# Keeping the v weights for two stages, moving the gelu-times-gate product to GpSimd, and a rescheduled last stage

### What is the reference?

```python
z = rms_norm(x) @ w_in                       # layer A, 1024 -> 3 x 2048
u, v, g = split(z, 3);  u = gelu(u);  v = layer_norm(gelu(v))
s = einsum('gts,bnsgc->bntgc', tril(w_s), v) + b_s      # per chunk of 128 positions
x1 = x + (u * s * silu(g)) @ w_out

xb, g = split(rms_norm(x1) @ b_w_in, 2)      # layer B, 1024 -> 2 x 1536
xc = conv_b + sum_k conv_w[k] * shift(xb, k) # causal, 4 taps
r, i = sigmoid(heads(xc) @ Wa + ba), sigmoid(heads(xc) @ Wx + bx)
a = exp(-8 * r * softplus(-lam));  b = sqrt(1 - a*a) * (i * xc)
h = scan(h = a*h + b);  x2 = x1 + (h * silu(g)) @ b_w_out
out = rms_norm(x2) * norm_f_w
```

### What does the change do?

The four v weight chunks of stage 0 get buffers of their own (over the not yet used B input weights and B's y tile) and serve stage 1 too, so that staging carries only u, g and output weights in those stages. The next block's x loads wait until the v units of the stage are done. In the u/g slots the product of gelu(u) and the gate moves from DVE to GpSimd, without its factor 0.5, which goes into the layer norm's weight and bias; the gating sum and its product come one slot later. B's tiles stand in other slots; for the first three blocks the square of the decay is a second exponential on ACT, not a product on GpSimd; x tiles use one PSUM bank there, and the other units seven. In the last stage, block 3's x1 stays in SBUF (no spill, no read back), its scaled copy goes to another buffer, block 2's output product comes first, and the first 6 of 12 channels of block 3's output product are summed ahead of the last ones. The diff, cut to its core:

```diff
-X_K = (7, 10, 13, 16, 18, 20, 22, 24, 26, 28, 30, 32)
+X_K = (7, 9, 11, 13, 15, 18, 21, 24, 27, 30, 33, 35)
+X_K_LAST = (7, 9, 11, 13, 15, 17, 19, 22, 25, 27, 29, 31)
 ALONE = 3 * NCB
...
-    return SLOTS * (m // NCB + 1) + X_K[m % NCB]
+        return TAIL + m - ALONE
+    return SLOTS * (m // NCB + 1) + (X_K_LAST if m // NCB == 2 else X_K)[m % NCB]
...
-SQ_AT = by_slot((x_slot(m + 2 - m % 3) + 1 if m >= ALONE else x_slot(m | 1) + 4, m) for m in range(NB))
-SCAN_AT = tile_slots(4, 5)
-Y_AT = tile_slots(5, 6)
+SQ_AT = by_slot((x_slot(m + 2 - m % 3) + 1 if m >= ALONE else x_slot(m | 1) + 3, m) for m in range(NB))
+SCAN_AT = tile_slots(4, 4)
+Y_AT = tile_slots(5, 5)
...
-OB_AT = by_slot((SLOTS * (tb + 2) + OB_K[i], (tb, i)) for tb in range(3) for i in range(8))
...
+def ob_slot(tb, i):
+    return SLOTS * (tb + 2) + (OB_K[i] if tb < 2 else i // 2)
...
+HALF = 6
+PART_AT = by_slot((TAIL + (10, 11, 12, 12, 13, 13, 14, 14)[i], i) for i in range(8))
...
+NSQ_AT = norm_slots((25, 26, 27, 28), (0, 0, 1, 1), (-4, -3, 0, 0))
+NSC_AT = norm_slots((30, 30, 31, 31), (3, 3, 4, 4), (-2, -2, 0, 0))
+NT_AT = norm_slots((32, 32, 33, 33), (5, 5, 6, 6), (0, 0, 1, 1))
...
     out = []
     for s in range(4):
-        out += [("V", s, 0), ("V", s, 1), ("V", s, 2)]
         if s >= 2:
-            out += [("oB", s - 2, 0), ("oB", s - 2, 1)]
-        out.append(("V", s, 3))
-        if s >= 2:
-            out += [("oB", s - 2, 2), ("oB", s - 2, 3)]
+            out += [("V", s, 0), ("V", s, 1), ("V", s, 2), ("oB", s - 2, 0), ("oB", s - 2, 1), ("V", s, 3),
+                    ("oB", s - 2, 2), ("oB", s - 2, 3)]
         out += [("UG", s, i) for i in range(8)]
         out += [("O", s, i) for i in range(4)]
     out += [("oB", 2, i) for i in range(4)]
...
+        return SLOTS * s + 32 + (2 * i + 1 if s < 3 else 4 + i)
+    return ob_slot(s, 2 * i + 1)
...
-WIN_AT = {33: 0, 41: 1, 47: 2, 55: 3}
+WIN_AT = {33: 0, 43: 1, 47: 2, 51: 3}
...
-            if k == 17:
+            if k >= 17:
                 out.append(("S", u - 1))
...
+        elif s < 4 and k == 32:
+            out.append(("S", 16 * s + 15))
...
+    vw = [Region(at).take("vw%d" % i, [128, 8, 512], BF16)
+          for i, at in enumerate([win_at + 12288 * k for k in (1, 2, 3)] + [yTB_at])]
+
+
+    rt = [Region(hTA_at).take("rt0", [128, 2, D], F32), Region(biasT_at).take("rt1", [128, 2, D], F32)]
+    xs3 = Region(vn_at).take("xs3", [128, 4, D], F32)
...
-    units = psum_units()
-    bank_of = {u: ps[2 + i % 6] for i, u in enumerate(units)}
-    before_of = {u: units[i - 6] for i, u in enumerate(units) if i >= 6}
...
+    units, mixed = psum_units()
+    bank_of, before_of, last_in = {}, {}, {}
+    for i, u in enumerate(units):
+        b = 1 + i % 7 if i < mixed else 2 + (i - mixed) % 6
+        bank_of[u] = ps[b]
...
+    def x_bank(m):
+        return ps[0] if m < ALONE else ps[m % 2]
...
+    def out_part(s, i):
+
+        return (i // 2, i % 2) if s < 3 else (i % 4, i // 4)
...
-            if s == 0:
-                e.dma_start(out=nfw[:, :], in_=nfw_d.partition_broadcast(128)).then_inc(d_nfw, 16)
+            else:
+                w.wait_ge(s_V, 16 * (s + 1))
             if s < 3:
                 for j in range(4):
                     if s == 0:
...
+            if s < 2:
+                load_quarter(s, 0)
+            if s == 0:
+                e.dma_start(out=nfw[:, :], in_=nfw_d.partition_broadcast(128)).then_inc(d_nfw, 16)
+            for q in (1, 2, 3):
+                if s < 3:
+                    transposed("A", s + 1, q - 1)
+                else:
+                    w.wait_ge(d_out[q - 1], 32)
+                load_quarter(s, q)
+            if s < 3:
                 for q in range(4):
                     spill(s, q)
-        for q in range(4):
-            w.wait_ge(d_sp[q], 64)
...
+            if j < 2:
+                w.wait_ge(s_G, 64)
+            else:
+                w.wait_ge(s_SS, 64)
+            for q in range(4):
+                w.wait_ge(d_sp[q], 48)
+            r = (2 * 4 + j) * 128
+            e.dma_start(out=rt[j // 2][:, j % 2, :], in_=x1_d[r:r + 128, :]).then_inc(d_r2[j], 16)
+        for tb in (2, 3):
+            for j in range(4):
+                store(tb, j)
         for j in range(4):
             w.wait_ge(d_out[j], 64)
 
...
+        def load_vw(i):
+            e.dma_start(out=vw[i][:, :, :], in_=a_pk_d[i].rearrange("k p n -> p k n")).then_inc(d_vw[i], 16)
+
         def load_winB(i):
+            if i >= 1:
+                w.wait_ge(s_V, 16 + 4 * i)
             e.dma_start(out=winB[i][:, :, :, :, :].rearrange("p c (k a) h n -> p (c k) (a h n)", a=2),
...
-        for n in range(3):
-            load_chunk(n)
+        for i in range(2):
+            load_vw(i)
         w.wait_ge(s_const, 2)
         for j in range(4):
             norm_rstd("A", 0, j, 1)
-        load_chunk(3)
+        for i in range(2, 4):
+            load_vw(i)
+        for n in range(4):
+            load_chunk(n)
...
-            if s < 4 and 16 < k <= 32:
-                for cc in ((0,) if k == 16 else (k - 17,)):
-                    u = 16 * s + cc
-                    w.wait_ge(s_SS, u + 1)
-                    w.wait_ge(s_GT, u + 1)
-                    e.tensor_tensor(out=vn[:, :, cc * 128:(cc + 1) * 128],
-                                    in0=TH[cc % 2][:, :].rearrange("p (j t) -> p j t", j=4),
-                                    in1=GU[cc % 2][:, :].rearrange("p (j t) -> p j t", j=4),
-                                    op=ALU.mult).then_inc(s_yT, 1)
-            for m in EXP_AT.get(g, ()):
+            if s < 4 and 16 <= k < 32:
+                cc = k - 16
+                u = 16 * s + cc
+                w.wait_ge(s_TG, u + 1)
+                w.wait_ge(s_GU, u + 1)
+                e.tensor_tensor(out=GU[cc % 2][:, :], in0=GU[cc % 2][:, :], in1=TH[cc % 2][:, :],
+                                op=ALU.mult).then_inc(s_GT, 1)
+            if s < 4 and 17 <= k <= 32:
+                cc = k - 17
+                u = 16 * s + cc
+                w.wait_ge(s_SS, u + 1)
+                w.wait_ge(s_GT, u + 1)
+                e.tensor_tensor(out=vn[:, :, cc * 128:(cc + 1) * 128],
+                                in0=TH[cc % 2][:, :].rearrange("p (j t) -> p j t", j=4),
+                                in1=GU[cc % 2][:, :].rearrange("p (j t) -> p j t", j=4),
+                                op=ALU.mult).then_inc(s_yT, 1)
+            for m in EXP_AT.get(g, ()) if s == 4 else ():
                 w.wait_ge(s_a, m + 1)
                 if aq_had(m) is None:
                     w.wait_ge(s_yT, 64)
                 elif aq_had(m) >= 0:
...
+            if s < 2:
+                w.wait_ge(d_vw[nb], 16)
+                wt = vw[nb]
+            else:
+                wt = chunk(("V", s, nb))[:, :].rearrange("p (k n) -> p k n", k=8)
             w.wait_ge(s_hT, 2 * (norm_q("A", s) + j) + 2)
...
+        def last_unit(b, i, c0, c1, first):
+
+            q, jp = i % 4, i // 4
+            wt = chunk(("oB", 2, q))[:, 0:3072].rearrange("p (c n) -> p c n", c=NCB)
+            for j2 in range(2):
+                j = 2 * jp + j2
+                for c in range(c0, c1):
+                    w.wait_ge(s_y, 3 * NCB + c + 1)
+                    ins = e.matmul(b[:, j2 * 256:(j2 + 1) * 256], lhsT=yB_buf(ALONE + c)[:, j * 128:(j + 1) * 128],
+                                   rhs=wt[:, c, :], start=(first and c == c0 and j2 == 0),
+                                   stop=(c == c1 - 1), skip_group_check=True)
+            return ins
...
-                if k == 17:
-                    gating(s, 0)
                 if k >= 17:
-                    gating(s, k - 16)
+                    gating(s, k - 17)
+            elif s < 4 and k == 32:
+                gating(s, 15)
...
+            for i in PART_AT.get(g, ()):
+                last_unit(bank(("P", i)), i, 0, HALF, True).then_inc(s_P, 1)
...
+            if (kind, tb) == ("B", 3):
+
+                w.wait_ge(s_oA, 24 + 4 + j // 2 * 4)
...
+            if m < ALONE:
+
+                if m >= 2:
+                    w.wait_ge(s_b, m - 1)
+                e.activation(out=aq_buf(m)[:, :], in_=at_buf(m)[:, :], func=AF.Exp,
+                             scale=k2[:, c:c + 1], bias=k2[:, c:c + 1]).then_inc(s_a2, 1)
...
+        def first_part(i):
+            w.wait_ge(s_P, i + 1)
+            part = result_part(3, i % 4, i // 4)
+            e.tensor_tensor(out=part, in0=part, in1=bank_of[("P", i)][:, :].rearrange("p (j n) -> p j n", j=2),
+                            op=ALU.add).then_inc(s_rP, 1)
...
-                w.wait_ge(s_TG, u + 1)
-                w.wait_ge(s_GU, u + 1)
-                e.scalar_tensor_tensor(out=GU[cc % 2][:, :], in0=GU[cc % 2][:, :], scalar=0.5,
-                                       in1=TH[cc % 2][:, :], op0=ALU.mult, op1=ALU.mult).then_inc(s_GT, 1)
-                for c2 in ((cc,) if cc >= 2 else (0, 1) if cc == 1 else ()):
-                    v = 16 * s + c2
```

(93 more changed lines are left out.)

166 lines of the change are left out of this document (94 added, 72 removed).

### What did one profiled run look like?

One profiled execution on the slowest core, in us unless ns is written; L12 is line 12 of the kernel. 1 busy time (PEld: TensorE's weight loads), 2 busy tenths in 40 slices (PEclk: granted clock), 3 DMA queues, 4 the chain that ended last, 5 costly groups with the idle time before them and its releaser, 6 DMA issues.

```text
span 964.7 us, 15010 instructions; the slowest of 8 cores (958.0 to 964.7 us)
## 1 busy us (share of the span) xinstructions
PE 805.5 (83%) x4716; PEld 465.1 (48%) x4716; DVE 596.7 (62%) x879; ACT 504.2 (52%) x779; POOL 376.1 (39%) x324
## 2 busy tenths in 40 slices
PE   1889999488888799899878899799978987698592
PEld 1434477233333376565334477465334465455262
DVE  1346652256777863546788773545798773568764
ACT  4223421345767844345757854435656753567831
POOL 2014441114456543013565652113456653024471
PEclk9999999799999999999999999999999999799796
DMA  9998999999965789886878679786879558300015
GB/s 185 223 156 123 158 175 204 162 213 157 160 97 77 130 153 166 178 117 86 133 155 152 97 147 177 162 127 92 141 134 173 81 95 159 105 1 2 0 67 196
DMA packets 108333, 128.18 MB, mean 133 GB/s; under 512 B 2656, under 2 KB 101856, under 8 KB 108256
## 3 DMA queue, kind: packets, MB, share of 16 engines
q0 software_dynamic: 82976, 83.63, 61.2%
q1 hardware_dynamic: 25280, 43.60, 14.7%
HBM read 194.06 MB, written 16.78 MB: 219 GB/s over the span
## 4 chain that ended last, share of the span: by engine, by line
PE 41%; DVE 25%; issue 11%; DMA 11%; ACT 8%; POOL 3%; DVEq 1%; ACTq 0%; SPq 0%; POOLq 0%
PE ps L685 10%; PE ps L663 9%; DMA stg<-a_pk 8%; DVE XC L1091 7%; PE ps L726 5%; DVE THI L1122 5%; PE ps L704 5%; PE ps L652 5%; DVE GU L1063 4%; PE ps L696 3%; DVE TH L1059 3%; PE ps L642 2%; DMA x<-xa 2%; ACT TH L869 1%; DVE TG L1107 1%
## 5 line engine op out<-in xcount | busy, mean ns | idle before, releaser
L663 PE MATMUL ps<-hTA,stg 128*128 128x512 bf16 x1024 | 242.7, 390 | 25.0 <-DVE TH L1070 15.7
L663 PEld LDWEIGHTS ps<-hTA,stg 128*128 128x128 bf16 x1024 | 99.6, 100 | 149.1 <-issue 46.7
L652 PE MATMUL ps<-stg,hTA 128*128 128x512 bf16 x512 | 123.4, 394 | 25.1 <-DMA stg<-a_pk 24.5
L1091 DVE SCALAR_TENSOR_TENSOR XC<-ps,par_sb,XC 128x511 f32<-128x511 f32 x144 | 107.5, 747 | 38.1 <-ACT halo L891 27.5
L589 POOL TENSOR_TENSOR vn<-TH,GU 128x512 bf16<-128x512 f32 x64 | 89.3, 1396 | 75.8 <-DVE TH L1070 73.2
L685 PE MATMUL ps<-stg,vn 128*128 128x256 bf16 x1024 | 114.4, 273 | 0.9 <-POOL vn L589 0.9
L519 POOL DMA_DIRECT2D stg<-a_pk x64 | 59.2, 925 | 141.9 <-PE ps L652 96.7
L685 PEld LDWEIGHTS ps<-stg,vn 128*128 128x128 bf16 x1024 | 100.1, 98 | 14.9 <-issue 1.1
L1021 DVE BATCH_NORM_STATS2 stats<-vn 128x6 f32<-128x512 bf16 x64 | 43.7, 691 | 96.1 <-ACT vn L858 96.0
L858 ACT ACTIVATE vn<-ps 128x512 bf16<-128x512 f32 x64 | 37.6, 592 | 115.6 <-PE ps L652 115.5
L696 PE MATMUL ps<-hTB,winB 128*128 128x512 bf16 x384 | 90.9, 380 | 4.7 <-DVE hTB L957 4.7
(11 more groups left out here) (98 smaller groups left out, 1136.4 us busy)
## 6 DMA issues: line engine op xcount, KB each, us to landing
stg<-a_pk POOLq DMA_DIRECT2D x64, 1024.0 KB, 13.1
xa<-x SPq DMA_DIRECT2D x48, 512.0 KB, 7.9
stg<-b_out POOLq DMA_DIRECT2D x12, 768.0 KB, 9.9
x<-xa SPq DMA_DIRECT2D x16, 512.0 KB, 8.4
out<-xa SPq DMA_DIRECT2D x16, 512.0 KB, 3.1
winB<-b_in POOLq DMA_DIRECT2D x4, 1536.0 KB, 38.5
ws_raw<-a_w_s SPq DMA_DIRECT2D x1, 512.0 KB, 22.6
bs_b<-a_b_s SPq DMA_DIRECT2D x1, 512.0 KB, 25.1
```

The costliest lines, as they stand in the source:

```text
L652: ins = e.matmul(b[:, :], lhsT=hTA[:, dk, j * 128:(j + 1) * 128], rhs=wt[:, dk, :], start=(dk == 0), stop=(dk == 7))
L663: ins = e.matmul(b[:, :], lhsT=wt[:, h, dk, n0:n0 + 128], rhs=hTA[:, dk, :], start=(dk == 0), stop=(dk == 7))
L1091: ins = e.scalar_tensor_tensor(out=XC[m % 2][:, sh:512], in0=ps[m % 2][:, 0:512 - sh], scalar=par[:, P_CW + t * 12 + c:P_CW + t * 12 + c + 1],
```

### How fast was the old version?

| | before |
|---|---|
| median of 3 runs | 968.35 us (967.75 to 1028.22) |
| profiled execution: time / span of its slowest core | 966.31 us / 964.7 us |
| PE matmul busy | 805.5 us (83%) |
| DVE busy | 596.7 us (62%) |
| ACT busy | 504.2 us (52%) |
| POOL busy | 376.1 us (39%) |
| granted PE clock, mean of the slowest core | 0.95 |

### What happened to the run time?

The kernel now needs 3.9% more time.

The changed kernel takes 1006.13 us (1003.88 to 1007.99) against 968.69 us: ratio 1.0389, 95% interval 1.0361 to 1.0417. It is 3.9% slower, outside the forecast range of 900 to 960 us. In some executions of every kernel here the cores of one die show a lower granted clock and the time is some per cent longer; ratios and intervals leave these out, and so do the times of experiments 4 and 6, where they would move the median.

The account below looks back on a forecast made before the run. The prediction took the kernel as bound by TensorE where inputs are ready, so its idle time counts: 968 less 16, 5, 21 and 20, plus 20, is about 926, stated as 928 us, range 900 to 960.

Parts of the forecast that it names:

- relieving VectorE and spreading B's tiles: u/g slots of stages 1 to 3: TensorE's idle time shrinks, an estimated 7 us in each stage, 21 us in all.
- The GpSimd product: Stage 0's 16 u/g slots, 58 us at 3.6 a slot, lose about 20 us; no cost in stages 1 to 3.
- The ring of one slot: u/g slots: gelu, tanh, gate, GpSimd product, final GpSimd product, then the next slot's gelu; about 4.9 us a slot.
- a slot takes 7 us already: u/g slots of stages 1 to 3: already 7 us each, so the ring of one slot, about 4.9 us, fits.
- The v weights: Kept weights save 16 us of TensorE waiting at stage 1's start, and later x loads about 5 us at stage 0's.
- The last stage: No spill or read back (6.0 and 5.95 us); scaling and half the last output product covered: 20 us in all.
- The prediction's own way to no gain: B's work stretches the ring to 7.5 us a slot in stages 1 to 3: about 973 us; within 2% had 0.14.

Follow-up runs that it names:

- experiments 4 and 6: Changed kernel with the product back on VectorE, plus either the second exponential undone (4): 984.9 us, or B's x tiles in the old slots (6): 980.6 us.

### Why was the prediction wrong?

The prediction summed gains of 62 us and a cost of 20 in stage 0, 42 us net; the kernel became 37 us slower (1006.1 against 968.7).

**The main cause is the rearranging of B's work (new tile slots, second exponential), for which the prediction had put down a gain.** It said that relieving VectorE and spreading B's tiles gives 7 us in each of stages 1 to 3, 21 in all. That step failed. Four runs with the gelu-times-gate product back on VectorE show it. With B's old tile slots and one exponential the rest of the change takes 943.5 us, a gain of 25. With the new tile slots instead it takes 984.9 us, with the second exponential instead 980.6, and with both 985.3. So either part costs about 40 us, and both together no more than one. The product on GpSimd costs the other 21 (1006.1). On the kernel before, the new slots alone made 1015.9 us of 968.6.

Where the slots' 40 us lie is read from the two runs that differ in the slots alone (943.5 and 984.9 us). The output products of stages 1 to 3 are 27.6 us longer and the v phases 18.0 (18 matmuls more in each), while the u/g phases, which lost the work, are only 5.7 shorter. The output products grew for two reasons. In stages 1 and 2 tiles moved into a phase in which PE never idles (34 matmuls more; 33.6 to 43.3 us in the changed kernel). In stage 3 no matmul was added, and PE waits instead: 7.5 of the 11.8 us more in the changed kernel are one wait for the last gating product, whose sum is late on VectorE behind a tile's convolution and scans.

The u/g phases hardly gained because their entry became slow. From the first to the second tanh stage 1 of the changed kernel takes 16.4 us instead of 3.5, stages 2 and 3 take 21.8 instead of 7.1. Two moved pieces stand there. The exponentials and roots of two of B's tiles came to lie ahead of the second gelu, 8.2 us of ScalarE. And in stages 2 and 3 B's y products came to stand ahead of the layer norm's reciprocal root in GpSimd's order; they wait up to 13.4 us for the end of B's output product, the root starts 7 us late, and VectorE waits 8.1 us for it. The late root is the smaller of the two: in stage 1 the root is in time and the interval is long all the same, and with the old slots and the second exponential, where the root is late in stage 2 but those exponentials lie further on, the interval there is 10.9 us. The prediction priced the slots by PE's idle time in a phase, and never asked what the moved work stands in front of. That slots and exponential cost is shown by runs; how the slots' cost splits is read from traces, for no run moved the y products or the exponentials alone.

**The GpSimd product.** The prediction charged it 20 us in stage 0 and nothing later. The ring of one slot is there: 4.67 us a slot, estimated 4.9, and stage 0's u/g phase went from 61.0 to 74.8 us (67.7 with the product back on VectorE). On the kernel before, the product alone cost 18 us in stage 0 and gave 16 us back in stages 1 to 3: 971.6 against 970.6 us. In the changed kernel its claim that in stages 1 to 3 a slot takes 7 us already, so that the ring fits, was wrong: opening the ring by an exchange of two orders gave 981.4 us, 25 less. The 7 us was a mean. In stage 1 of the kernel before, the time from tanh to tanh runs from 2.1 to 14.6 us, and short slots make up for long ones; in the changed kernel, with the ring, none of stages 1 to 3 is under 4.67 us.

**The second exponential was not priced.** It joins the exponentials and roots of a pair of tiles into one stretch of 8.2 us on ScalarE. With the ring, in which each gelu waits for the slot before, undoing the exponential alone gave 980.6 us, also 25 less. Without the ring and with the new slots undoing it brought nothing (984.9 against 985.3 us); with the old slots it was worth 37 us (980.6 against 943.5). These costs don't add, and the runs don't settle why. One shared piece is seen: either part puts y products ahead of the root, so undoing one leaves that stall. But with the old slots and the second exponential it adds only some 4 us to the first u/g slot (10.9 against 7.1), in each of two stages, so it doesn't account for 37. How ring, stretch and entry share the 25 us is not settled either.

**The v weights: right, but smaller.** Predicted 16 us in stage 1 and 5 at the start. In the kernel with three parts undone (old tile slots, one exponential, product on VectorE) stage 1's v phase is 10.0 us shorter (61.3 to 51.3), and stage 0's u/g phase ends 3.5 us earlier (130.3 to 126.8). At the start the transfers are the limit: the 16 engines' DMA share is 1.01 in the first 130 us of the kernel before, so with v units that end 10 us earlier PE waits for u/g weights instead (5.3 us with three parts undone). In the changed kernel stage 1's v phase holds 18 more matmuls of B's tiles (224 against 206), and is only 3.9 us shorter.

**The last stage: mis-sized.** Predicted 20 us, measured 0.7 in the changed kernel and 5.4 with three parts undone. Spill and read back are gone, but block 2's output product, now ahead of the tiles and begun when its weights have landed (a transfer of 10.2 us on the chain), delays the first tile: from the last matmul of stage 3's output product to it 16.6 us before, 23.5 after. From the first to the last tile's x product it takes 78.6 us (74.0 before, with that work in between), so PE was not the limit there. Only the end is shorter, 61.4 to 49.2 us.

**The prediction's own way to no gain** was a ring stretched to 7.5 us a slot by B's work, at 973 us. In stage 2 of the changed kernel the mean from tanh to tanh is indeed 7.5 us, but not by a stretched ring: most slots take 4.7 to 8 us, and it is the first that takes 21.8. Nor did it price the output products of stages 1 to 3, which carry 31 of the 40 us by which the profiled span grew.

### What carries over to other kernels?

When work moves to another slot, list for each engine what it now stands in front of and what it waits for: one short operation waiting on GpSimd and one stretch of exponentials on ScalarE held TensorE at the start of a phase, and none of these engines is full in any table of busy times. Work moved into a phase in which TensorE never idles is paid in full, and gains elsewhere only if that place was limited by TensorE. Parts that stall the same place hide each other, so undoing one at a time can acquit them all; put one alone on the kernel before, and undo all but one.

### What did the runs show of the hardware?

A table load of ScalarE takes 1283 ns, and the next activation follows within 0.02 us (276.24 plus 1.28, then 277.54). The Trainium skill, page "ScalarE: Activation LUTs", section "What ACT_TABLE_LOAD costs", adds a drain of about 1380 ns to about 1283 ns; the load agrees, but no such drain is seen in this timeline, where the root ends at 276.22 and the load starts at 276.24; the 22 loads ahead of roots have 0.4 us of idle time before them in all. TensorE's granted clock fell behind the slow entry. With the new slots alone TensorE worked 1.31 of the 10 us before 480.0, and from there to 487.8 the granted clock was 0.50 of full speed, the lower of its two levels (1.2 and 2.4 GHz): a 128x512 matmul at 480.24 took 0.63 us, the same operation in the kernel before 0.38 (at 460.90). Over the first 25 us of the phase the granted clock was 0.74, and 0.93 before. So the idle time at the entry was followed by slower matmuls.
